# The first two memory-key units multiplied without a split, and the gate unit moved ahead of the RG-LRU gate pairs

### What does this kernel compute?

```python
mk = (memf @ w_mem_k).reshape(bp, N_MEM, MEM_HEADS, MEM_HEAD_DIM)      # the K units
# samples (4 tokens a core) attend to their own cache
s  = einsum('blhd,bmhd->bhlm', q, mem_k) * (MEM_HEAD_DIM ** -0.5)      # scores, "BS"
o  = einsum('bhlm,bmhd->blhd', softmax(s), mem_v)                      # values, "BO"
# RG-LRU: rg_gate is unit "G"; the two block products are the gate pairs
r  = sigmoid(einsum('blki,kij->blkj', u, w_a) + b_a)
i  = sigmoid(einsum('blki,kij->blkj', u, w_i) + b_i)
rg_out = h * silu(rg_gate)                                             # h: the recurrence
```

### What does the change do?

K 0 and K 1 are multiplied in one pass of fp32 from `wraw` and `m_raw`; the split begins with K 2, VectorE makes the low parts of the even units instead of the odd ones, and the halves of unit 0 are gone. `m_raw` moves into the room of the last x tile, whose load now waits for K 1 and the split of the memory. Two warm-up matmuls are dropped. In RG tiles 1 to 6, G i goes ahead of GT, GU and GV of tile i-1. In BS and BO the two loops are swapped, so that neighbouring matmuls go to different groups of 32 columns.

```diff
-WARM = 20
+WARM = 18
+UNSPLIT = 2
...
-    s += [..., copy, ("GT", 0),
-          ("GU", 0), ("GV", 0), ("G", 1), ("RCV", 1), ("FA", 0)]
+    s += [..., copy, ("G", 1),
+          ("GT", 0), ("GU", 0), ("GV", 0), ("RCV", 1), ("FA", 0)]
     for i in range(2, NT - 1):
...
-              ("RCV", i), ("GT", i - 1), ("GU", i - 1), ("GV", i - 1), ("G", i)] + ...
+        s += [..., copy, ("RCV", i), ("G", i), ("GT", i - 1), ("GU", i - 1), ("GV", i - 1)]
...
-SPLIT = [n for n in range(UNITS) if ORDER[n][0] in ("K", "V", "P", "R")]
-LO_BY_DVE = [n for n in SPLIT if n == 0 or n < 2 * NT and n % 2]
+SPLIT = [n for n in range(UNSPLIT, UNITS) if ORDER[n][0] in ("K", "V", "P", "R")]
+LO_BY_DVE = [n for n in SPLIT if n < 2 * NT and n % 2 == 0]
...
+                if k == NT - 1:
+                    sp.wait_ge(*filled("K", UNSPLIT - 1, 0))
+                    sp.wait_ge(m_lod, 4)
                 sp.dma_start(x_raw[:, k, 1, :], A["xT"][k]).then_inc(x_in[k], 16)
...
+                if kind == "K" and i < UNSPLIT:
+                    o = take("K", i, 0)
+                    for k in range(NT):
+                        if i == 0 and k % 4 == 0:
+                            pe.wait_ge(m_in[k // 4], 16)
+                        last = mm(o[:, 0:NM], wraw[:, n % SLOTS, k * P:(k + 1) * P], m_raw[:, k, :], start=k == 0, stop=k == NT - 1)
+                    give(last, "K", i, 0)
...
-                    for h in range(MH):
-                        for d in range(2):
+                    for d in range(2):
+                        for h in range(MH):
                             last = mm(o[32 * h:32 * h + 32, 0:NM], b_q[:, 2 * h + d, :], ck[:, 2 * h + d, :], start=d == 0,
                                       stop=d == 1, skip_group_check=True)
...
-                    for h in range(MH):
-                        for m in range(2):
+                    for m in range(2):
+                        for h in range(MH):
                             last = mm(o[32 * h:32 * h + 32, 0:MD], b_pt[:, m, 32 * h:32 * h + 32], cv[:, m, h * MD:(h + 1) * MD],
                                       start=m == 0, stop=m == 1, skip_group_check=True)
...
-            split_memory(0)
-            split_memory(1)
-            dve.wait_ge(half_hi, 1)
-            tt(wlo[:, 0, FIRST], wraw[:, 0, FIRST], whi[:, 0, FIRST].bitcast(F32), ALU.subtract).then_inc(half_lo, 1)
-            lo_units(1)
-            for j in range(2, 4):
+            for j in range(4):
                 split_memory(j)
```

More of the change, by code:

```diff
@@ L52 @@
 XO = OT + 4
-FIRST, SECOND = slice(0, 512), slice(512, 1024)
 THIRDS = ((0, 344), (344, 688), (688, T))
@@ L122, in make_schedule @@
     first, middle, end, copy = thirds("R", 1)
-    s += [first, ("ST", 7), middle, ("GH", 0), ("ZS", 7), ("GS", 0), ("STS", 1), ("YO", 7), end, ("SQ", 7), ("YQ", 7), copy, ("GT", 0),
-          ("GU", 0), ("GV", 0), ("G", 1), ("RCV", 1), ("FA", 0)]
+    s += [first, ("ST", 7), middle, ("GH", 0), ("ZS", 7), ("GS", 0), ("STS", 1), ("YO", 7), end, ("SQ", 7), ("YQ", 7), copy, ("G", 1),
+          ("GT", 0), ("GU", 0), ("GV", 0), ("RCV", 1), ("FA", 0)]
     for i in range(2, NT - 1):
         first, middle, end, copy = thirds("R", i)
-        s += [first, ("GS", i - 1)] + ([("OR", i - 3)] if i > 2 else []) + [middle, ("GH", i - 1)] + ([("RMS", 1)] if i == 2 else []) + [("FB", i - 2), ("FD", i - 2), end, copy,
-              ("RCV", i), ("GT", i - 1), ("GU", i - 1), ("GV", i - 1), ("G", i)] + ([("OS", 0)] if i == 2 else []) + [("FA", i - 1)]
+        s += [first, ("GS", i - 1)] + ([("OR", i - 3)] if i > 2 else []) + [middle, ("GH", i - 1)] + ([("RMS", 1)] if i == 2 else [])
+        s += [("FB", i - 2), ("FD", i - 2), end, copy, ("RCV", i), ("G", i), ("GT", i - 1), ("GU", i - 1), ("GV", i - 1)]
+        s += ([("OS", 0)] if i == 2 else []) + [("FA", i - 1)]
     first, middle, end, copy = thirds("R", 7)
@@ L243, in hybrid_step @@
             x_raw = sb(c, "x_raw", [P, NT, 2, T])
+        x_flat = x_raw[:].rearrange("p k a t -> p k (a t)")
+        m_raw = x_flat[:, NT - 1, 0:NT * NM].rearrange("p (k m) -> p k m", m=NM)
         xs = sb(top, "xs", [P, NT, 2, T], F32R)
@@ L288, in hybrid_step @@
         with ExitStack() as a:
-            with ExitStack() as c:
-                m_raw = sb(c, "m_raw", [P, NT, NM])
             m_l, m_h = sb(a, "m_l", [P, NT, NM], F32R), sb(a, "m_h", [P, NT, NM], F32R)
@@ L331, in hybrid_step @@
         y_sq = d_n[:, 0:OT], d_e[:, 0:OT]
-        x_flat = x_raw[:].rearrange("p k a t -> p k (a t)")
         scaled = x_flat[:, 0, 0:NT * OT].rearrange("p (t i) -> p t i", i=OT)
@@ L339, in hybrid_step @@
         landed = [sem(f"unit_landed{i}") for i in range(SLOTS)]
-        half_hi, half_lo = sem("half_hi"), sem("half_lo")
         hi_done, lo_pool, lo_dve = sem("hi_done"), sem("lo_pool"), sem("lo_dve")
@@ L586, in _ @@
                 n = UNITS_OF.get((kind, i))
-                if n is not None and n:
+                if n is not None:
                     pe.wait_ge(*unit_ready(n))
-                if kind == "K":
+                if kind == "K" and i < UNSPLIT:
                     o = take("K", i, 0)
                     for k in range(NT):
-                        if i == 0 and k in (0, 4):
-                            pe.wait_ge(*((half_lo, 1) if k == 0 else unit_ready(0)))
-                        if i == 0 and k % 2 == 0:
+                        if i == 0 and k % 4 == 0:
+                            pe.wait_ge(m_in[k // 4], 16)
+                        last = mm(o[:, 0:NM], wraw[:, n % SLOTS, k * P:(k + 1) * P], m_raw[:, k, :], start=k == 0, stop=k == NT - 1)
+                    give(last, "K", i, 0)
+                elif kind == "K":
+                    o = take("K", i, 0)
+                    for k in range(NT):
+                        if i == UNSPLIT and k % 2 == 0:
                             pe.wait_ge(m_lod, k // 2 + 1)
@@ L866, in hi_units @@
                         act.wait_ge(*unit_used(SPLIT[made[0] - SPLITS]))
-                    cols = slice(0 if n else SECOND.start, UNIT)
-                    fn(whi[:, hi_slot(n), cols], wraw[:, n % SLOTS, cols], ACT.Copy).then_inc(hi_done, 1)
+                    fn(whi[:, hi_slot(n), :], wraw[:, n % SLOTS, :], ACT.Copy).then_inc(hi_done, 1)
                     made[0] += 1
@@ L894, in _ @@
                 fn(m_h[:, 2 * j:2 * j + 2, :], m_raw[:, 2 * j:2 * j + 2, :], ACT.Copy).then_inc(m_hid, 1)
[L895 to L898, removed]
             for kind, i in SCHEDULE:
@@ L901, in _ @@
                 if n is not None:
-                    hi_units(SPLITS + n if n < 2 else split_due(n))
+                    hi_units(split_due(n))
                     if NT <= n < 2 * NT:
@@ L1107, in lo_units @@
                         dve.wait_ge(*hi_ready(n))
-                        cols = slice(0 if n else SECOND.start, UNIT)
-                        tt(wlo[:, n % SLOTS, cols], wraw[:, n % SLOTS, cols], whi[:, hi_slot(n), cols].bitcast(F32),
+                        tt(wlo[:, n % SLOTS, :], wraw[:, n % SLOTS, :], whi[:, hi_slot(n), :].bitcast(F32),
                            ALU.subtract).then_inc(lo_dve, 1)
@@ L1154, in _ @@
                 if n is not None:
-                    lo_units(SPLITS + n if n < 2 else split_due(n))
+                    lo_units(split_due(n))
                 if kind == "K":
```

### Where does the old version spend its time?

One profiled execution on the slowest core, in us unless ns is written; L12 is line 12 of the kernel. 1 busy time (PEld: TensorE's weight loads), 2 busy tenths in 40 slices (PEclk: granted clock), 3 DMA queues, 4 the chain that ended last, 5 costly groups with the idle time before them and its releaser, 6 DMA issues.

```text
span 466.2 us, 7880 instructions; the slowest of 8 cores (463.7 to 466.2 us)
## 1 busy us (share of the span) xinstructions
PE 450.9 (97%) x3192; PEld 427.0 (92%) x3192; DVE 294.7 (63%) x536; ACT 204.5 (44%) x348; POOL 94.3 (20%) x54
## 2 busy tenths in 40 slices
PE   8899999999999999999999999999999999999993
PEld 7897689999999999999999999989899999999992
DVE  3324453523772556856855848865899679598786
ACT  4447630421123333133113133226958786686842
POOL 0444200020401222022022001040450531523200
PEclk9999999999999999999999999999999999999998
DMA  8999989650972720220220220006265052264511
GB/s 241 316 329 326 320 258 264 204 177 4 259 219 58 214 92 13 78 91 0 92 89 4 91 89 2 1 1 191 82 160 145 3 148 57 90 173 125 197 61 49
DMA packets 18331, 61.94 MB, mean 133 GB/s; under 512 B 2552, under 2 KB 4216, under 8 KB 17784
## 3 DMA queue, kind: packets, MB, share of 16 engines
q1 hardware_dynamic: 18296, 61.44, 43.3%
HBM read 57.68 MB, written 3.76 MB: 132 GB/s over the span
## 4 chain that ended last, share of the span: by engine, by line
PE 87%; ACT 4%; DMA 4%; issue 1%; POOL 1%; DVE 1%; SPq 1%; DVEq 0%; ACTq 0%
PE bank L543 19%; PE bank L545 17%; PE bank L544 17%; PE bank L560 16%; DMA wraw<-in_w_stream 4%; PE bank L737 3%; PE bank L725 3%; PE bank L812 3%; PE bank L802 1%; ACT L1044 1%; POOL wlo L523 1%; PE bank L650 1%; PE bank L829 1%; PE bank L668 1%; ACT r_tva L1044 1%
## 5 line engine op out<-in xcount | busy, mean ns | idle before, releaser
L543 PE MATMUL bank<-xs,whi 128*128 128x344 f32 (+1 forms) x432 | 140.9, 326 | 0.1
L544 PE MATMUL bank<-xs,whi 128*128 128x344 f32 (+1 forms) x432 | 137.7, 319 | 0.0
L545 PE MATMUL bank<-xs,wlo 128*128 128x344 f32 (+1 forms) x432 | 137.5, 318 | 0.0
L523 POOL TENSOR_TENSOR wlo<-wraw,whi 128x1024 fp32r<-128x1024 f32 x25 | 66.1, 2642 | 232.8 <-ACT whi L868 232.8
L543 PEld LDWEIGHTS bank<-xs,whi 128*128 128x128 f32 x432 | 81.3, 188 | 1.4 <-issue 0.9
L545 PEld LDWEIGHTS bank<-xs,wlo 128*128 128x128 f32 x432 | 81.2, 188 | 0.0
L544 PEld LDWEIGHTS bank<-xs,whi 128*128 128x128 f32 x432 | 81.2, 188 | 0.0
L1133 DVE SCALAR_TENSOR_TENSOR cy<-xpad,par,cy 128x1031 f32<-128x1031 f32 (+2 forms) x60 | 75.8, 1263 | 2.1
L560 PE MATMUL bank<-x_own,wraw 128*128 128x132 f32 (+1 forms) x544 | 66.5, 278 | 0.0
L560 PEld LDWEIGHTS bank<-x_own,wraw 128*128 128x128 f32 x544 | 63.7, 190 | 2.3 <-issue 2.0
L887 ACT ACTIVATE xpad<-bank 128x344 f32<-128x344 f32 x36 | 16.4, 455 | 65.7 <-PE bank L545 65.7
(11 more groups left out here) (300 smaller groups left out, 742.1 us busy)
## 6 DMA issues: line engine op xcount, KB each, us to landing
wraw<-in_w_stream SPq DMA_DIRECT2D x92, 512.0 KB, 5.8
x_raw<-in_xT SPq DMA_DIRECT2D x8, 514.0 KB, 11.1
m_raw<-in_memT SPq DMA_DIRECT2D x2, 512.0 KB, 5.8
ck<-in_cache_k SPq DMA_DIRECT2D x1, 1024.0 KB, 13.1
cv<-in_cache_v SPq DMA_DIRECT2D x1, 1024.0 KB, 8.2
w_rg<-in_w_rg SPq DMA_DIRECT2D x8, 128.0 KB, 2.6
out_mem_v<-vm SPq DMA_DIRECT2D x1, 1024.0 KB, 11.5
out_mem_kT<-kT SPq DMA_DIRECT2D x1, 1024.0 KB, 9.1
```

Of the source, the lines that this page charges most:

```text
L523: nc.gpsimd.tensor_tensor(wlo[:, n % SLOTS, :], wraw[:, n % SLOTS, :], whi[:, hi_slot(n), :].bitcast(F32), ALU.subtract).then_inc(lo_pool, 1)
L543: mm(out, lh, rh, start=first, stop=False, skip_group_check=skip)
L544: mm(out, lh, rl, start=False, stop=False, skip_group_check=skip)
L545: return mm(out, ll, rh, start=False, stop=last, skip_group_check=skip)
```

### How fast was the old version?

| | |
|---|---|
| median of 2 runs | 469.02 us |
| the profiled execution's own time | 468.32 us |
| its span, slowest core (4) | 466.2 us |
| spans of the 8 cores | 463.7 to 466.2 us |
| TensorE matmul busy | 450.9 us, 97% |
| VectorE / ScalarE / GpSimd busy | 294.7 / 204.5 / 94.3 us |
| granted TensorE clock, mean | 0.997 |
| chain that ended last: TensorE / ScalarE / DMA | 87% / 4% / 4% |
| samples' scores (L677) and values (L709) in that chain, 16 records each | 1.02 us and 1.09 us |

### What was expected?

The prediction took TensorE, busy for 97% of the span, as the bound, so only idle time could be won: 1.0 (start) + 2.4 (RG tiles) + 0.1 (loops) = 3.5 us, giving 465.5 us, range 463.8 to 468.3.

### Did it help?

The kernel now needs 0.51% more time.

The change made the kernel a little slower: 471.56 us (median of 12 runs) against 469.14 us (median of 10 runs), a ratio of 1.0051 with a 95% interval of 1.0041 to 1.0062, so 2.4 us. The medians count every run, the ratios and their intervals leave out those in which cores of one die had a lower granted clock (2 of the 10 before, 3 of the 12 after).

What follows compares the result with a forecast made beforehand.

Steps and rivals of the forecast that it cites:

- The start gains 1.0 us: Start of the kernel: with VectorE subtracting in 1.4 us, K 2 begins at about 16.0 instead of 17.07, gaining 1.0 us.
- The first two units, K 0 and K 1, take about 3.5 us each unsplit: Start: K 0 and K 1 still end before 16 us; the rest of their saving turns into waiting for unit 2.
- the table is loaded by the time the first pair ends: RG tiles: with G's 1.80 us in front, the table-load wait before the gate pairs goes; idle there was 2.8 us.
- The next window, now right behind the pairs, waits about 0.1 us: RG tiles: ScalarE still reads GV's bank, giving back about 0.1 us a tile; net gain of the order 2.4 us.
- The swapped loops of the samples' attention give 0.1 us: BS and BO: the loops were already fast, so swapping them gains 0.1 us together.
- The way to a slower kernel: RG tiles: G's tanh waits for the gate buffer, VectorE 1.5 us late in six tiles: about 477 us; over 2% slower 0.02.

### Why was the prediction wrong?

The prediction was 465.5 us (463.8 to 468.3), 3.5 us faster; the kernel came out 2.4 us slower, at 471.56 us.

**The main cause.** Moving the gate unit (G, 1.80 us of TensorE) ahead of the gate pairs (GT, GU and GV, six products that ScalarE reads out with a tanh) took away what covered ScalarE's late read-outs. ScalarE needs the tanh table before it can read out the pairs, and in both orders the load (1.28 us) begins only when the first pair product is there. Behind the pairs, the gate unit's 1.80 us hid the backlog; ahead of them they hide nothing, and TensorE waits about 0.7 us before the last pair and 0.6 us before the first window (product group) of the next tile's rg_x projection. A tile takes 19.42 us instead of 18.63. The order alone, put into the kernel before, took it from 468.51 to 473.29 us (ratio 1.0098); the change without the order ran at 467.21 us (0.9972), and the two together, 3.3 us, allow the measured 2.4 within their intervals. The changed kernel with nothing added but a one-column tanh that loads the table some 5 us earlier in five tiles ran at 466.28 us (0.9958), with a period of 18.30 us.

Point by point:

- *The start gains 1.0 us: the third memory-key unit, K 2, is the first that is split, its landing does not move, and VectorE splits it faster than GpSimd did.* Right. It landed at 13.6 us (13.5 before), was split in 1.24 us (estimated 1.4), and K 2 began 1.06 us earlier. The changed kernel without the new order of the RG tiles was 1.3 us faster than before (0.8 to 1.8), the swapped loops included.
- *The first two units, K 0 and K 1, take about 3.5 us each unsplit and still end before 16 us.* Right: 7.07 us for both, ending at 14.9.
- *With the gate unit's 1.80 us in front, the table is loaded by the time the first pair ends, and the 2.8 us of waits before the pairs go.* This is the step that failed. It took the load for something ScalarE does as soon as it is free. The row behind it, a load at 350.59 us, right behind the window's read-out, fitted two readings, since the first pair product had just ended too (350.49). In the changed kernel the load began at 351.80 us, after 1.80 us of idle time, when the first pair product had ended. Of the 2.8 us the row put only 1.7 down to the pairs' read-outs. The other 1.1 did go, all but 0.1; the 1.7 became 3.3 before the pairs and 2.6 before the next windows, 5.9 us in all.
- *The next window, now right behind the pairs, waits about 0.1 us.* Mis-sized, because it rested on the step before: the wait was 0.6 us. With the table loaded early it is 0.3 us. The sum had a slip as well: 2.8 us less 0.1 in each of six tiles is 2.2, not 2.4.
- *The swapped loops of the samples' attention give 0.1 us.* Right in sum, by one trace of each: scores 1.02 to 1.00 us, values 1.09 to 1.00 us.
- *The way to a slower kernel was that ScalarE's tanh of the gate unit, waiting for the recurrence on VectorE, would stand ahead of the pairs' read-outs.* Wrong mechanism: that tanh belongs to a schedule entry of its own (GS) in the next tile and did not move (in the trace it runs at 361.64 us, behind the read-outs). What held ScalarE was its wait for the first pair product, and then the table load.

What stays open: a time for the early table in tiles 3 to 6 alone, since none of its runs can be compared; on four cores with an undisturbed clock the slowest had a span 1.2 us shorter than before in the old order and about 1.1 in the new. Put into the kernel before in tiles 2 to 6, the early load won nothing (468.91 us, ratio 1.0008), though the period fell to 18.15 us. The trace has 1.9 us of wait in tile 2, which goes when the load there does, and on the slowest core another 1.5 us at half the granted clock behind it; how often the clock fell in the other runs was not traced.

### What carries over to other kernels?

Work that stands between a producer and the next user of its buffers may be there as cover: before moving it ahead, ask what the reader of the buffers is doing in that time, and lay its queue out again for the new order. In this kernel the table load was part of the read-out it preceded and started only when that read-out's wait was over. What moved it was a tiny activation of the same kind ahead of the wait. It has to stand where ScalarE is truly idle in every tile: in the one tile where it was not, the extra 1.28 us became 1.9 us of waiting for TensorE and, on one core, 1.5 us more of lowered clock, and the whole gain was gone.

### What did the runs show of the hardware?

- The order in which matmuls of 32-column groups are issued hardly mattered. Sixteen records of 256 columns took 1.02 us with two matmuls in a row on one group, and 1.00 us with neighbours on different groups, about 63 ns a record; 8 records of the same length on the full 128 columns took 1.73 us, 216 ns a record.
- Two fp32 units of 128x1024 weights by 256 columns took 7.07 us in one pass, 3.53 us each; a three-pass split unit of the same size takes 2.83 us (24 matmuls at 0.118 us), once its parts are there. The longer form cost nothing here, since the unit behind them had to be waited for in any case: 1.1 us of wait were left.
- A short stall can cost more than itself. In one run four cores had the same wait of 1.9 us, after matmuls back to back. On one of them the granted clock then fell to 0.50 for some 3 us, which cost 1.5 us; on the other three it stayed at 1.00.
- A period can be the same within 0.05 us on all cores (18.63, 19.42, 18.30 or 18.15 us on each of cores 4 to 7) while the time at which they reach the first of these tiles differs by 5 us in one run (338.42 to 343.55 us in the kernel before with the tanh table loaded early in tiles 2 to 6). ScalarE began to round the same weight unit at 320.6 us on the first core, with no wait behind it, and at 324.2 us on the last, with 1.9 us of wait and then the lowered clock. The slowest core then sets the time, and a gain on the others is not seen.
